# An encoder trunk on eight cores: the order of the even layer's turns, stacked values in the odd layer, and the first loads

## The chip, the cores and the metric

The kernel runs on one Trainium2 chip, on all 8 cores of it, as one launch. The cores don't exchange data. The metric is the time of the slowest core on the device, in microseconds (us), as a median over runs. PE is the matmul engine (TensorE), PEld its weight load, DVE is VectorE, ACT is ScalarE, POOL is GpSimd, SP is SyncE, and a trailing q marks an engine's own instruction queue (SPq issues DMAs).

## The reference

The input x is one sequence of 512 tokens, a grid of 8 rows by 64 columns, with 1024 features, float32. There are two residual layers of a mixer, each followed by a dense SwiGLU layer with 2816 hidden features, and a last RMSNorm.

```python
def reference(x, ...):
    h = x
    # layer 0 (even): z = rmsnorm(h) @ w_in, split in c_q (256), c_kv (128), k_pe (32), q/k/v of mixer B
    #   mixer A: q = rmsnorm(c_q) @ w_q_up, kv = rmsnorm(c_kv) @ w_kv_up, 8 heads, full softmax, rotary key part
    #   mixer B: 8 heads, rotary, three dilated windows joined by their softmax denominators
    h = h + concat(o_a, o_b) @ w_out
    h = h + (silu(rmsnorm(h) @ w_gate) * (rmsnorm(h) @ w_up)) @ w_down
    # layer 1 (odd): 16 heads of 64, each token sees 8 rows x 16 columns of the grid round it
    qkv = rmsnorm(h) @ w_qkv
    s = q @ k.T * 64 ** -0.5 + rpb            # masked outside the window
    h = h + (softmax(s) @ v) @ w_out
    h = h + swiglu(rmsnorm(h))
    return rmsnorm(h)
```

## The kernel before, in words

Each core owns 8 grid columns, 64 tokens (NQ), and computes the even layer for a window of 23 columns, 184 tokens (W), which is all that its own tokens see in the odd layer. Tokens lie along the free dimension and features along the partitions, so an activation is a set of 8 tiles (KT) of 128 x 184; in the even layer keys and values are computed for all 512 tokens.

**Weights** come from memory in chunks of at most 128 x 1024 float32 (512 KB), one DMA each, all issued by SyncE (`load`, L481) in the order of their use. The list `SLOTS` is that order written out, and every engine walks through it: `ckv`, `kpe`, `cq`, `vB`, `vA`, `A`, `B` (even layer's projections), `eo` (its output projection, 8 chunks), `u0` and `d0` (first dense layer, up and down), `c` (odd layer, 24 chunks: keys, queries and values of each of 8 pairs of heads), `oo` (8), `u1` (44), `d1` (22). Each chunk lands in a place of one of eight regions (`CHUNKS_IN`); a region opens at a slot (`OPENS`), and `_places` gives each chunk the place that is free first. SyncE waits until the chunk before it in that place has been used or split. Region LATE opens at the residual norm of the odd layer, when the tiles of the first dense layer are done with.

**Precision.** Most products are made in three or two passes of a reduced float32: `split` on ACT writes a rounded high part (L892) and `split` on DVE the rest (L1171), in a ring of four pairs of tiles, planned ahead in `SPLIT_AT`. `product` makes hi x hi, hi x lo, lo x hi. `pair_product` (L516, L517) streams both parts of an activation behind one weight tile, 368 columns, and then 184 with the low weights.

**Start.** SyncE issues the norm weights (`gain`, L483), then the first chunk and the five parts of x (L487) in between; ACT issues the constants (`cst`: identity, ones, a pair sum). For each of 8 tiles of x ACT writes `xn_hi`, DVE `xn_lo` (L1370), and PE makes three products of 512 columns.

**Even layer.** For each group of three tiles of scores t, PE makes scores, ACT exponentials, DVE reciprocals, POOL the division (`normalise`, L1525), PE turns the tile (L577), ACT or DVE copies it back (`turned`), and PE makes the outputs (L596). After a chunk `A`, ACT copies the keys (`keys_a`, two copies to `kA`), and after query products it copies the swapped halves for the rotary part (`sw`). `eo` (L757) adds over the 8 heads' pairs k for each of 8 output tiles m, in the order `EO_TILES`.

**Dense layer 0.** The norm of its input is a sum of squares on PE (L686), a square root on ACT (`root`, L908), which needs the square root's table, and a reciprocal on DVE. The gate's activation needs another table (L963).

**Odd layer.** For each pair of heads q: 8 pair products of the keys (`K_BANK`), 16 small products of the own tokens' queries (L796), 8 pair products of the values (`V_BANK`). ACT copies the products with the low part (`keys_low`, `values_low`), DVE adds and multiplies with the norm (L1313, L1315, `values_c`), PE turns the values (L619), makes scores (L610), turns the probabilities (L626) and makes the outputs (L639). The lag of each step behind its chunk is `pair_at(s, lag)`, with three slots in a pair.

**End.** `oo`, `u1` and `d1` are computed for the own 64 tokens alone, from unsplit weights, with the tokens as the stationary operand (L671, L672): 64 columns are loaded and 512 stream. There is little work for a chunk of weights.

Of the kernel before, what the change touches and what calls it, by code (L numbers as in the profile page):

```python
# [19 lines left out]
F32 = mybir.dt.float32  # L20
# [23 lines left out]
REST = W - P  # L44
OFF1 = 3 * HD
PTW = OFF1 + W
KC = W // 2
# [16 lines left out]
def _slots():  # L64
# [5 lines left out]
    s += [("c", i) for i in range(24)] + [("oo", i) for i in range(7)] + [None, ("oo", 7)]  # L70
# [11 lines left out]
C0 = AT["c", 0]  # L82
BLOCK_END = [AT["u1", min(8 * b + 7, 2 * FT - 1)] for b in range(BLOCKS)]
WIDTH = {"A": 5 * P, "eo": 8 * P, "u0": 8 * P, "d0": 8 * P, "c": 8 * P, "oo": 8 * P, "u1": 8 * P, "d1": 8 * P}
PHASES = ["ckv", "kpe", "cq", "vB", "vA", "A", "B", "eo", "u0", "d0", "c", "oo", "u1", "d1"]
EO0, U0, CC0, OO0, U1 = [CHUNK[phase, 0] for phase in ("eo", "u0", "c", "oo", "u1")]
# [6 lines left out]
def split_cols(c):  # L93

    phase, i = CHUNKS[c]
    if phase == "A":
        return 4 * P, 5 * P
    if phase in ("ckv", "kpe", "vB", "vA", "u0", "d0") or (phase == "B" and i % 4 < 2) or (phase == "c" and i % 3 != 1):
        return 0, width(c)
    return None  # L100
# [19 lines left out]
OPENS = {NEAR: -1, EARLY: AT["eo", 7] + 2, LATE: AT["d0", FT - 1] + 2, RING1: AT["c", 23] + 1, RING2: AT["c", 23] + 1,  # L120
         LAST: AT["c", 21] + 10, MIDDLE: AT["d0", 0] + 3, TOP: -1}
# [3 lines left out]
def freed(c):  # L125

    if c in WIDE_NO:
        return SLOT_OF[c] - 1
    return SLOT_OF[c] + 1


def _places():
# [4 lines left out]
    for c in range(U0, len(CHUNKS)):  # L137
        first = min(range(len(free)), key=lambda k: free[k])
        _, region, n = free[first]
        found[c] = (region, n)  # L140
        free[first] = (freed(c), region, n)
# [30 lines left out]

LANDINGS = []
# [5 lines left out]

def _split_slot(c):  # L180
# [4 lines left out]
    before, n = raw_before(c), WIDE_NO[c]  # L185
    after = 0 if before is None else SLOT_OF[before] + 2
# [11 lines left out]

X_PARTS = [(0, 1), (1, 2), (2, 4), (4, 6), (6, 8)]
# [6 lines left out]
SUM_AT = {n: i + 1 for i, n in enumerate(["ev", "col", "kv", "q", "f0", "od", "f1"])}  # L206


def build(nc, xT, gains, consts, tabK, tabA, tabB, tabBq, lnc, cmask, bias, fin_rows, streams, out):
    ctx = ExitStack()  # L210
    with ctx:
# [23 lines left out]
        row_sum, row_scale = small[:, 101:102], small[:, 102:103]  # L235

# [41 lines left out]
        with attention:  # L278
# [3 lines left out]
            k_low = allocate(attention, "k_low", [P, W])  # L282
            v_low = allocate(attention, "v_low", [P, W])
            q_rows = allocate(attention, "q_rows", [P, P])
            kC = allocate(attention, "kC", [P, 2, W])
            qC = allocate(attention, "qC", [P, 2, P])
            vT = allocate(attention, "vT", [P, 2, W])
            vC = allocate(attention, "vC", [P, 2, 2 * P])
            pC = allocate(attention, "pC", [P, 2, W])
# [10 lines left out]
        xo = o[:].rearrange("p k w -> p (k w)")[:, S:2 * S].rearrange("p (k n) -> p k n", n=NQ)  # L300
        second_ring = ExitStack()
# [15 lines left out]
        with late:  # L317
# [11 lines left out]
        K_BANK, V_BANK, SC_C, TURN_C, Q_BANK = 0, 2, 4, 5, 6  # L329
        OWN, LAST_NORM, DOWN = (1, 2), 3, 6  # L330
# [9 lines left out]
        chunk_used, ss_done, score_done, pt_done, pv_done, vt_done, eo_done, turned_done, hidden_turned, q_turned = [sem(n) for n in (  # L340
            "chunk_used ss_done score_done pt_done pv_done vt_done eo_done turned_done hidden_turned q_turned").split()]

        w_hi_ready, xn_hi_done, sq_act, root_done, csq_done, cn_hi_done, kpe_low, kpe_act, vA_done, vB_act, kA_done, swap_done, \
            exp_done, pt_act, o_act, xb_act, sqb_done, gate_low_done, silu_done, up_low_done, h_high, k_low_done, q_rows_done, v_low_done, vC_done, ptC_done, oP_act, half_act, y_squared, fin_act, \
            own_silu_done = [sem(n) for n in (
                "w_hi_ready xn_hi_done sq_act root_done csq_done cn_hi_done kpe_low kpe_act vA_done vB_act kA_done swap_done "
                "exp_done pt_act o_act xb_act sqb_done gate_low_done silu_done up_low_done h_high k_low_done q_rows_done v_low_done vC_done ptC_done oP_act half_act y_squared fin_act "
# [4 lines left out]
            h_done, rmsq_done, k_sum, kC_done, q_done, v_sum, vTC_done, oP_dve, half_dve, xP_done, \  # L352
# [3 lines left out]
                "h_done rmsq_done k_sum kC_done q_done v_sum vTC_done oP_dve half_dve xP_done "  # L356
# [12 lines left out]
        def pair_at(s, lag):  # L369

            q, r = divmod(s - lag - C0, 3)
# [63 lines left out]

        def raw_to_split(c):
            a, b = split_cols(c)
# [19 lines left out]
        def _(sp):  # L457
            def load(c):
                place = raw_place(c)[0]
                e = raw_before(c)  # L460
                if e is not None:
                    if split_cols(e) and CHUNKS[e][0] != "A":
# [13 lines left out]
                if e is None and region in (RING1, RING2):  # L476
                    sp.wait_ge(chunk_used, after_chunk("c", 23))
                if e is None and region == LAST:
                    sp.wait_ge(pv_done, 16)
                phase, i = CHUNKS[c]  # L480
                sp.dma_start(raw(c), streams[phase][i]).then_inc(landed[place], 16)  # L481

            sp.dma_start(gain[:], gains).then_inc(gain_landed, 16)  # L483
# [4 lines left out]
            for c in range(3, len(CHUNKS)):  # L488
# [15 lines left out]
        def _(pe):  # L504
# [95 lines left out]
            def turn_queries(q):  # L600
# [3 lines left out]
                mm(ps[:, Q_BANK, P:P + NQ], q_rows[:], pair_sum[:, 0:NQ], start=True, stop=True).then_inc(q_turned, 1)  # L604
# [7 lines left out]
            def values_c(q):  # L612
                pe.wait_ge(vTC_done, q + 1)
                if q:
                    pe.wait_ge(ptC_done, q)
                else:
                    pe.wait_ge(*copied(NT - 1))
                for k in range(2):
                    last = nc.tensor.transpose(ps[0:KC, TURN_C, k * P:(k + 1) * P], vT[:, q % 2, k * KC:(k + 1) * KC], ident)  # L619
# [1117 lines left out]
```

## Time and profile before

| | us |
|---|---|
| median of 3 runs (lowest, highest) | 464.52 (464.02, 464.58) |
| the profiled execution's own time | 463.85 |
| its slowest span, core 7 | 461.8 |
| spans of cores 0 to 7 | 461.7, 461.5, 461.2, 460.7, 461.5, 459.1, 460.4, 461.8 |
| busy in the span: PE, PEld, DVE, ACT, POOL | 434.8, 348.5, 268.8, 227.7, 60.9 |
| moved by DMA | 106.61 MB |

The span runs from the first to the last instruction of a core; the time of an execution is a little longer. The page's busy times are those of core 7. A row of the timeline has the start in us, the duration, the engine, the line, the operation, what it writes and reads, their shapes, how many alike stand together, and in brackets how long the engine had been idle before and what released it ("issue": nothing that the profile shows).

On core 7 the even layer lasts to about 166 us, the first dense layer to 324, the 24 chunks `c` to 382.4, `oo` to 392.5, `u1` from 394.9 to 435.5, `d1` to 456.

### The profile page before, as it was taken

The numbers are of one execution on the slowest core, as the hardware profiler recorded it, in microseconds if no ns is written. First come the engines' busy times: TensorE is split into PE (matmuls) and PEld (weight loads), VectorE is DVE, ScalarE is ACT, GpSimd is POOL, SyncE is SP. The second block draws the span as 40 slices with busy tenths as digits, with TensorE's granted clock in tenths as the row PEclk, the third lists the DMA queues.
The fourth block names the chain that finished last, engine by engine and source line by source line (L and its number), as shares of the span: only waits on it lengthen the run. The fifth ranks groups of instructions, "written<-read, shape, count | busy, mean of one in ns | idle before, by whom it ended". The sixth has DMA issues, their size and how long they took to land.

```text
span 461.5 us, 7348 instructions; the slowest of 8 cores (459.1 to 461.8 us)
## 1 busy us (share of the span) xinstructions
PE 434.8 (94%) x2754; PEld 348.5 (76%) x2754; DVE 268.8 (58%) x447; ACT 227.7 (49%) x406; POOL 60.9 (13%) x66
## 2 busy tenths in 40 slices
PE   2899999998989989999999999999899999899995
PEld 1688877766668979999999999999789994333531
DVE  1978556666544274799988885666657662312101
ACT  3744465756363365667667663555555642401201
POOL 2110413352334000140000000001100000000000
PEclk9999999999999999999999999999999999999999
DMA  8983233110153759999998779977699999999992
GB/s 215 314 275 108 69 97 97 46 46 1 45 152 125 227 193 307 318 354 318 322 366 262 240 224 287 320 222 225 173 309 333 342 320 267 330 341 342 304 335 69
DMA packets 33602, 106.61 MB, mean 231 GB/s; under 512 B 3936, under 2 KB 5728, under 8 KB 33568
## 3 DMA queue, kind: packets, MB, share of 16 engines
q1 hardware_dynamic: 32672, 104.72, 71.6%
q10 hardware_dynamic: 896, 1.44, 1.0%
q8 instruction: 22, 0.36, 0.3%
q14 instruction: 12, 0.10, 0.1%
HBM read 105.88 MB, written 0.26 MB: 230 GB/s over the span
## 4 chain that ended last, share of the span: by engine, by line
PE 83%; ACT 5%; DVE 4%; issue 3%; DMA 2%; POOL 1%; SPq 0%; ACTq 0%; DVEq 0%
PE ps L516 24%; PE ps L671 13%; PE ps L517 10%; PE ps L509 4%; PE ps L510 4%; PE ps L511 4%; PE ps L757 4%; PE ps L577 2%; PE ps L596 2%; PE ps L796 2%; DMA x_all<-in_xT 2%; PE ps L569 2%; ACT w_hi L892 1%; ACT sw L892 1%; PE ps L672 1%
## 5 line engine op out<-in xcount | busy, mean ns | idle before, releaser
L516 PE MATMUL ps<-xb,w_hi 128*128 128x368 f32 x240 | 70.6, 362 | 1.9 <-DVE w_lo L1171 0.9
L516 PE MATMUL ps<-xb,wf_hi 128*128 128x368 f32 x240 | 70.2, 361 | 0.8 <-DVE xb L1275 0.5
L517 PE MATMUL ps<-xb,w_lo 128*128 128x184 f32 x240 | 59.5, 248 | 0.0
L517 PE MATMUL ps<-xb,wf_lo 128*128 128x184 f32 x240 | 59.2, 247 | 0.0
L1171 DVE TENSOR_TENSOR w_lo<-w_raw,w_hi 128x512 fp32r<-128x512 f32 (+2 forms) x36 | 34.5, 962 | 22.6 <-ACT w_hi L892 22.5
L516 PEld LDWEIGHTS ps<-xb,w_hi 128*128 128x128 f32 x240 | 45.2, 188 | 3.0 <-DVE w_lo L1171 1.9
L516 PEld LDWEIGHTS ps<-xb,wf_hi 128*128 128x128 f32 x240 | 45.1, 188 | 1.4 <-DVE xb L1275 0.7
L517 PEld LDWEIGHTS ps<-xb,w_lo 128*128 128x128 f32 x240 | 45.9, 191 | 0.0
L517 PEld LDWEIGHTS ps<-xb,wf_lo 128*128 128x128 f32 x240 | 45.9, 191 | 0.0
L892 ACT ACTIVATE w_hi<-w_raw 128x512 fp32r<-128x512 f32 (+2 forms) x36 | 26.5, 743 | 12.6 <-PE ps L517 6.0
L1171 DVE TENSOR_TENSOR w_lo<-w_early,w_hi 128x1024 fp32r<-128x1024 f32 x21 | 26.4, 1260 | 7.6 <-ACT w_hi L892 7.6
L1525 POOL TENSOR_TENSOR p<-p,small 128x512 f32<-128x512 f32 x24 | 25.7, 1079 | 33.7 <-DVE small L1196 33.7
L1171 DVE TENSOR_TENSOR wf_lo<-w_early,wf_hi 128x1024 fp32r<-128x1024 f32 x22 | 27.4, 1255 | 4.5 <-ACT wf_hi L892 4.5
L509 PE MATMUL ps<-xn_hi,w_hi 128*128 128x512 f32 x40 | 19.7, 492 | 10.1 <-DVE xn_lo L1370 9.9
L516 PE MATMUL ps<-h,w_hi 128*128 128x368 f32 x96 | 27.6, 359 | 0.3 <-DVE w_lo L1171 0.3
L892 ACT ACTIVATE wf_hi<-w_early 128x1024 fp32r<-128x1024 f32 x22 | 22.9, 1051 | 2.7 <-PE ps L517 2.4
L517 PE MATMUL ps<-h,w_lo 128*128 128x184 f32 x96 | 23.8, 248 | 0.0
L892 ACT ACTIVATE w_hi<-w_early 128x1024 fp32r<-128x1024 f32 x21 | 22.0, 1053 | 2.7 <-PE ps L517 2.2
L516 PE MATMUL ps<-h,wf_hi 128*128 128x368 f32 x80 | 22.9, 358 | 0.2 <-DVE wf_lo L1171 0.2
L757 PEld LDWEIGHTS ps<-o,w_raw 128*128 128x128 f32 x128 | 20.1, 190 | 3.9 <-issue 3.9
L757 PE MATMUL ps<-o,w_raw 128*128 128x184 f32 x128 | 21.4, 320 | 1.3 <-issue 0.7
L509 PEld LDWEIGHTS ps<-xn_hi,w_hi 128*128 128x128 f32 x40 | 8.3, 208 | 16.6 <-issue 12.3
(275 smaller groups left out, 993.9 us busy)
## 6 DMA issues: line engine op xcount, KB each, us to landing
w_early<-in_w_u SPq DMA_DIRECT2D x36, 512.0 KB, 15.0
w_early<-in_w_d SPq DMA_DIRECT2D x24, 512.0 KB, 12.2
w_raw<-in_w_u SPq DMA_DIRECT2D x19, 512.0 KB, 10.9
w_early<-in_w_c SPq DMA_DIRECT2D x12, 512.0 KB, 7.1
w_raw<-in_w_d SPq DMA_DIRECT2D x11, 512.0 KB, 9.8
w_late<-in_w_u SPq DMA_DIRECT2D x10, 512.0 KB, 17.2
w_raw<-in_w_B SPq DMA_DIRECT2D x16, 256.0 KB, 2.9
w_raw<-in_w_eo SPq DMA_DIRECT2D x8, 512.0 KB, 4.8
```

Of the source, the lines that this page charges most:

```text
L509: mm(dst, lhs[0], rhs[0], start=first, stop=False, **kw)
L510: mm(dst, lhs[0], rhs[1], start=False, stop=False, **kw)
L511: return mm(dst, lhs[1], rhs[0], start=False, stop=final, **kw)
L516: mm(halves(dst[:, 0:2 * n], n), lhs[0], pair, start=first, stop=False, skip_group_check=True)
L517: return mm(dst[:, 0:n], lhs[1], pair[:, 0, :], start=False, stop=final, skip_group_check=True)
L569: last = mm(dst, qB[:, buf, Q_LO[r]:Q_LO[r] + P], kB[:, buf, :], start=True, stop=True)
L577: last = nc.tensor.transpose(ps[:, PTB + t % 2, k * P:(k + 1) * P], p[:, t % 4, k * P:(k + 1) * P], ident)
L671: mm(ps[0:NQ, bank, 0:n], lhs, w[:, 0:n], start=first, stop=final)
L757: last = mm(ps[:, m // 2, (m % 2) * W:(m % 2 + 1) * W], raw_tile(c, j), o[:, k, :], start=(k == 0 and m % 2 == 0), stop=(k == 7), skip_gro ...
L892: return nc.scalar.activation(out, in_, ACT.Copy, scale=scale)
L1171: return tt(out, full, high.bitcast(F32), sub)
L1525: tt(pu, pu, rden[:, t:t + 1].to_broadcast([P, n]), mul).then_inc(norm_done, 1)
```

## The change

- **Start.** The norm weights' DMA goes to ACT's queue, in place of the constants', which ACT issues after the second tile of x. The high and low parts of the first tile of x, and its three products, are made in two halves of 256 columns.
- **Turns.** On ACT `keys_a` stands ahead of `turned` in a slot, instead of after the splits.
- **Output projection.** `EO_ORDER` puts two tiles of the first chunk last, and makes the last two tiles of the seventh chunk in the eighth chunk's slot.
- **Tables.** ACT evaluates a square root of one column after the last chunk `eo`. The split of the third chunk of `u0` moves to follow the second's.
- **Stacked values.** The 8 value chunks become phase `cv`, ahead of the pairs: the tokens are stationary and the weights of all 16 heads stream, 512 columns at a time. The window's 184 tokens are two groups: 120 (V1) in two banks, with three products; the other 64 with their high and low parts side by side on the partitions, in two more banks, with two products. The norm is applied as a column to each (`norm_column`, `rcol_c`). `values_low`, `values_c` and the turns of the values go. The pairs keep queries (first) and keys, two slots each. `xb`'s low part is stored with its last 64 tokens first.
- **Places.** The value chunks lie in the first eight places of region EARLY, and are split at once there with a stride (`values_raw`); they are freed when the last of them is split. SyncE issues the first five chunks of the pairs ahead of them. `k_low` lies in the tile of the mask, `q_rows` and `qC` in the tile `o`, and the probabilities in the tile of the bias.

The diff, cut to its core:

```diff
-    s += [("c", i) for i in range(24)] + [("oo", i) for i in range(7)] + [None, ("oo", 7)]
+    s += [("cv", k) for k in range(KT)] + [("c", i) for i in range(16)]
+    s += [("oo", i) for i in range(6)] + [None, ("oo", 6), ("oo", 7)]
...
 def freed(c):
+    if CHUNKS[c][0] == "cv":
+        return SLOT_OF[CV_LAST] - 1
...
+        if CHUNKS[c][0] == "cv":
+            first = [(region, n) for _, region, n in free].index((EARLY, CHUNKS[c][1]))
...
+LOADS[_cv:_kq + 5] = [*range(_kq, _kq + 5), *range(_cv, _kq)]
...
+EO_ORDER[0] = [0, 1, 4, 5, 6, 7, 2, 3]
+EO_ORDER[7] = EO_ORDER[6][6:] + EO_ORDER[7]
+EO_ORDER[6] = EO_ORDER[6][:6]
...
-                    if split_cols(e) and CHUNKS[e][0] != "A":
+                    if CHUNKS[e][0] == "cv":
+                        sp.wait_ge(w_lo_ready, SPLIT_NO[CV_LAST] + 1)
+                    elif split_cols(e) and CHUNKS[e][0] != "A":
...
-            sp.dma_start(gain[:], gains).then_inc(gain_landed, 16)
...
+            def norm_column():
+                pe.wait_ge(rms_done, ROOT_AT["od"])
+                mm(ps[0:V1, OB, 2 * P:2 * P + 1], rms_b[:, 0:V1], ident[:, 0:1], start=True, stop=True)
+                for a in (0, HD):
+                    last = mm(ps[a:a + HD, OB, 2 * P + 1:2 * P + 2], rms_b[:, V1:W], ident[:, 0:1], start=True, stop=True)
+                last.then_inc(ss_done, 1)
...
-            def values_c(q):
-                pe.wait_ge(vTC_done, q + 1)
...
-                for k in range(2):
-                    last = nc.tensor.transpose(ps[0:KC, TURN_C, k * P:(k + 1) * P], vT[:, q % 2, k * KC:(k + 1) * KC], ident)
...
                 elif phase == "eo":
                     if i == 0:
-                        pe.wait_ge(swap_done, 8)
-                    for j in range(8):
-                        k, m = EO_TILES[8 * i + j]
+                        pe.wait_ge(swap_done, 7)
+                    for n in EO_ORDER[i]:
+                        k, m = EO_TILES[n]
+                        if i == 0 and m == 2:
+                            pe.wait_ge(swap_done, 8)
...
+                elif phase == "cv":
+                    pe.wait_ge(xb_low, KT + i + 1)
+                    hi, lo = parts(c)
+                    for g in range(2):
+                        w = slice(g * S, (g + 1) * S)
+                        product(ps[0:V1, V_BANK + g, :], (xb[:, i, 0, 0:V1], xb[:, i, 1, NQ:W]), (hi[:, w], lo[:, w]), i == 0, i == KT - 1)
+                        both = xb[:, i, :, :].rearrange("p z n -> p (z n)")[:, V1:W + NQ]
+                        mm(ps[:, V_BANK + 2 + g, :], both, hi[:, w], start=(i == 0), stop=False)
+                        last = mm(ps[:, V_BANK + 2 + g, :], both, lo[:, w], start=False, stop=(i == KT - 1))
...
+                for e in range(c, CV_LAST + 1) if CHUNKS[c] == ("cv", 0) else (c,):
+                    act.wait_ge(landed[raw_place(e)[0]], LANDINGS[e])
...
-                copy(k_low[:], ps[:, K_BANK + q % 2, W:2 * W]).then_inc(k_low_done, 1)
+                copy(k_low[:, V1:W], ps[:, K_BANK[q % 2], W:W + NQ])
+                copy(k_low[:, 0:V1], ps[:, K_BANK[q % 2], W + NQ:2 * W]).then_inc(k_low_done, 1)
...
-            act.dma_start(cst[:, 0:2 * P + NQ], consts).then_inc(cst_landed, 16)
+            act.dma_start(gain[:], gains).then_inc(gain_landed, 16)
             split(0)
             act.wait_ge(gain_landed, 16)
             for k in range(KT):
                 act.wait_ge(x_landed[X_PART[k]], 16)
                 g = GAIN["ev"] + k
-                copy(xn_hi[:, k, :], x_all[:, k, :], gain[:, g:g + 1]).then_inc(xn_hi_done, 1)
+                for a in ((0, S // 2) if k == 0 else (0,)):
+                    b = a + S // 2 if k == 0 else S
+                    copy(xn_hi[:, k, a:b], x_all[:, k, a:b], gain[:, g:g + 1]).then_inc(xn_hi_done, 1)
+                if k == 1:
+                    act.dma_start(cst[:, 0:2 * P + NQ], consts).then_inc(cst_landed, 16)
...
+                if past(s)[0] == "A":
+                    keys_a(past(s)[1])
                 t = tile_at(s, 3)
                 if t is not None and t % 3 != 1:
                     turned(t)
...
+                if past(s) == ("eo", 7):
+                    nc.scalar.activation(row_scale, gain[:, EPS_COL:EPS_COL + 1], ACT.Sqrt)
                 for c in SPLIT_AT.get(s, ()):
-                    split(c)
+                    if c != U0 + 2:
+                        split(c)
+                    if c == U0 + 1:
+                        split(c + 1)
...
-                if phase == "A":
-                    keys_a(i)
...
+                if past(s) == ("cv", 7):
+                    act.wait_ge(chunk_used, after_chunk("cv", 7))
+                    act.wait_ge(odcol_done, 1)
+                    copy(vC[0:V1, 0, :], ps[0:V1, V_BANK, :], rcol_c[0:V1, 0:1]).then_inc(vC_act, 1)
+                    for m in (2, 3):
+                        copy(vC[HD:P, m, :], ps[HD:P, V_BANK + m, :], rcol_c[HD:P, 1:2]).then_inc(vC_act, 1)
```

## Rows read from the trace of the kernel before

**Rows 1.** Time of each core: span, mean granted clock.

```profile
core 0: 461.7 us, clock 0.993
```

**Rows 2.** Core 7 by stretch: busy us, PEclk, DMA share, GB/s.

```profile
382.40:394.90 12.50, 10.77 (x71) 4.28 (x71) 4.03 (x14) 3.40 (x11) 0.49 (x1) 1.00 0.82 254
```

**Rows 3.** Core 0 by stretch, same columns as before.

```profile
334.90:382.40 47.50, 46.74 (x415) 42.51 (x417) 29.21 (x77) 24.71 (x63) 3.45 (x7) 1.00 1.00 325
382.40:394.90 12.50, 10.76 (x72) 4.29 (x74) 4.16 (x14) 3.39 (x11) 0.49 (x1) 1.00 0.96 279
```

**Rows 4.** Timeline of core 7's start: start, us, engine, line.

```profile
0.74 0.39 SPq L483 DMA_DIRECT2D gain<-in_gains  x1
...
15.89 3.27 DVE L1370 SCALAR_TENSOR_TENSOR xn_lo<-x_all,gain,xn_hi 128x512 fp32r<-128x512 f32 x4
```

**Rows 5.** Timeline, core 7, turn of the last A pair.

```profile
108.22 0.60 ACT L892 ACTIVATE pt<-ps 128x512 f32<-128x512 f32 x1 [2.42 <-PE ps L577]
...
109.24 1.18 ACT L892 ACTIVATE kA<-ps 64x512 f32<-64x512 f32 x2
...
110.52 1.49 PE L747 MATMUL ps<-xq,w_raw 128*128 128x184 f32 x8 [1.47 <-issue]
...
115.24 0.66 PE L577 MATMUL ps<-cst,p 128*128 128x128 f32 x4 [0.69 <-POOL p L1525]
```

**Rows 6.** Timeline, core 7, even layer's output projection.

```profile
140.55 1.47 PE L596 MATMUL ps<-pt,vA 128*64 128x184 f32 x16 [0.29 <-issue]
...
165.89 1.33 PE L757 MATMUL ps<-o,w_raw 128*128 128x184 f32 x7 [0.61 <-DVE o L1385]
```

**Rows 7.** Timeline, core 7, root of the first residual norm.

```profile
178.91 1.28 ACT L908 ACT_TABLE_LOAD   x1
...
180.20 0.42 ACT L908 ACTIVATE rms_b<-ps,gain 128x184 f32<-128x184 f32 x1
...
184.29 0.44 PE L516 MATMUL ps<-xb,w_hi 128*128 128x368 f32 x1 [0.88 <-DVE w_lo L1171]
```

**Rows 8.** Timeline of PE, core 7, products of 512 columns.

```profile
30.31 0.39 PE L509 MATMUL ps<-w_hi,xn_hi 128*128 128x512 f32 x1
...
35.00 0.39 PE L511 MATMUL ps<-w_hi,xn_lo 128*128 128x512 f32 x1
```

**Rows 9.** Timeline, core 7, one head pair of the odd layer.

```profile
351.17 0.42 PE L619 MATMUL ps<-cst,vT 128*92 128x128 f32 x2
...
353.74 0.45 PE L639 MATMUL ps<-ptC,vC 92*64 92x64 f32 x8
...
358.35 0.42 PE L619 MATMUL ps<-cst,vT 128*92 128x128 f32 x2
```

**Rows 10.** Timeline, core 7, copies and splits within a pair.

```profile
352.10 1.04 ACT L892 ACTIVATE wf_hi<-w_early 128x1024 fp32r<-128x1024 f32 x1
...
353.18 1.22 DVE L1171 TENSOR_TENSOR wf_lo<-w_early,wf_hi 128x1024 fp32r<-128x1024 f32 x1 [0.79 <-ACT wf_hi L892]
...
356.87 0.32 ACT L892 ACTIVATE k_low<-ps 128x184 f32<-128x184 f32 x1 [1.49 <-PE ps L517]
...
357.80 0.35 DVE L1313 TENSOR_TENSOR kC<-ps,k_low 128x184 f32<-128x184 f32 x1
```

**Rows 11.** Timeline, core 7, PE's waits as the odd layer starts.

```profile
326.21 0.43 PE L516 MATMUL ps<-xb,wf_hi 128*128 128x368 f32 x1 [0.46 <-DVE xb L1275]
...
334.91 0.55 PE L610 MATMUL ps<-kC,qC 128*128 128x184 f32 x2 [1.32 <-issue]
```

**Rows 12.** SyncE's queue, core 7, first loads of region LATE.

```profile
328.99 5.04 SPq L481 DMA_DIRECT2D w_late<-in_w_oo  x8
```

**Rows 13.** Core 0, tile w_raw, 431 to 462: durations, first, last.

```profile
L671 PEld LDWEIGHTS ps<-w_raw,hP x10: 137/137/137, 449.6 to 455.2; 128*64 128x64 f32 x10
...
L481 SPq DMA_DIRECT2D w_raw<-in_w_d x3: 1222/1837/1838, 430.3 to 433.5; - x3
...
DMA to landing us min/median/max: 19.9/20.2/20.5
```

More of the change, by code:

```diff
@@ L137, in _places @@
     for c in range(U0, len(CHUNKS)):
-        first = min(range(len(free)), key=lambda k: free[k])
+        if CHUNKS[c][0] == "cv":
+            first = [(region, n) for _, region, n in free].index((EARLY, CHUNKS[c][1]))
+        else:
+            first = min(range(len(free)), key=lambda k: free[k])
         _, region, n = free[first]
@@ L183, in _split_slot @@
         return max(SLOT_OF[c] - 2, 0)
-    before, n = raw_before(c), WIDE_NO[c]
-    after = 0 if before is None else SLOT_OF[before] + 2
+    before, n = raw_before(CV_LAST if CHUNKS[c][0] == "cv" else c), WIDE_NO[c]
+    after = 0 if before is None else _used_slot(before) + 2
     after = max(after, SLOT_OF[WIDE[n - RING]] + 2 if n >= RING else AT["u0", 0] - 4 + n)
@@ L487, in _ @@
                 sp.dma_start(x_all[:, a:b, :], xT[:, a:b, :]).then_inc(x_landed[n], 16)
-            for c in range(3, len(CHUNKS)):
+            for c in LOADS[3:]:
                 load(c)
@@ L796, in use @@
                             last = mm(ps[h0:h0 + NQ, Q_BANK, 0:P], xo[:, k, :], raw_tile(c, k), start=(k < 2), stop=(k >= KT - 2))
-                    if part == 2 and q >= 2:
-                        pe.wait_ge(v_sum, q - 1)
-                    for k in range(0 if part == 1 else KT):
-                        if i == 0:
-                            pe.wait_ge(xb_low, KT + k + 1)
-                        last = pair_product(ps[:, bank, :], tile(c, k), xb[:, k, :, :], k == 0, k == KT - 1)
+                    else:
+                        if q == 0:
+                            pe.wait_ge(vC_act, 1)
+                        if q == 1:
+                            pe.wait_ge(vC_dve, 1)
+                        if q >= 2:
+                            pe.wait_ge(k_sum, q - 1)
+                        for k in range(KT):
+                            last = pair_product(ps[:, K_BANK[q % 2], :], tile(c, k), xb[:, k, :, :], k == 0, k == KT - 1)
                 elif phase == "oo":
@@ L1274, in residual_low @@
                     dve.wait_ge(xb_act, KT * n + m + 1)
-                    stt(out=dst[:, 1, :], in0=x[:, m, :], scalar=gain[:, g:g + 1], in1=dst[:, 0, :].bitcast(F32), op0=mul, op1=sub
-                        ).then_inc(xb_low, 1)
+                    for a, b, to in ((0, V1, NQ), (V1, W, 0)) if n else ((0, W, 0),):
+                        last = stt(out=dst[:, 1, to:to + b - a], in0=x[:, m, a:b], scalar=gain[:, g:g + 1],
+                                   in1=dst[:, 0, a:b].bitcast(F32), op0=mul, op1=sub)
+                    last.then_inc(xb_low, 1)
             def gate(q):
```

223 lines of the change are left out of this document (114 added, 109 removed).

## The prediction

> **What bounds the kernel now.** I read the cores first, then the page's chain of waits, then the busy time by stretch, then the timeline round each edit. The cores lie close together [rows 1], at 0.993 of the full clock or better, so no core or die stands out, and the clock enters no term. In the chain that ended last, 83% of the span is PE's; the other engines come in only where PE waits. So a saving counts where it shortens PE's stream or takes away one of its waits, until something else arrives last. The busy shares by stretch name that something: from 334.9 us the DMA engines of core 0 are busy 1.00 of the time at 325 GB/s, and still 0.96 of it in the next 12.5 us, while core 7 has 0.82 there [rows 2, 3]. From the odd layer on the weights stream without a gap, and PE must not overtake them.
>
> **The start.** The norm weights' issue (0.39 us on SyncE's queue [rows 4]) goes to ScalarE's queue, the constants follow behind the second input tile, and the first tile is cut in halves. The input's issues move up by 0.39 us, and some 184 KB leave their way, 0.57 us at 325 GB/s; the first half can start the pipeline some 0.3 us sooner. All three together are the top, 1.3 us. Nothing is the bottom: the compressed-key product ends behind four low-part operations of VectorE, 3.27 us in one row without a gap [rows 4], and if their landings do not move, neither do they. I take 0.6. The constants are not read until the first norm, well behind.
>
> **The even layer's turns.** ScalarE's order was turned tile, split, keys (1.18 us for the two copies), swaps; now the keys go ahead of the turned tile. At the last A pair ScalarE had been idle 2.42 us before that tile [rows 5], so the keys move into idle time and the swaps behind them start 1.18 us earlier. PE waited 1.47 us at its query products for this chain, and 0.69 us at the next turn, which hangs on GpSimd behind the swaps. The first wait goes, a part of it comes back in the second (to about 0.95), and the turn starts some 1.2 us earlier: the gain is 1.2; 0.5 (1.18 less 0.69) if that turn's own tile holds it. The other A pairs I put at nothing: there ScalarE has no such gap.
>
> **The output projection.** In its first chunk two tiles move back, so that PE need not wait for the last swap. Behind it comes the product at 140.55, which already waits 0.29 us [rows 6] for the copies after the same swaps: what is saved ahead of it is waited for there, nothing. In the last chunks two tiles of the seventh now fill the slot ahead of the wait of 0.61 us at 165.89. Each is one of the seven products of 1.33 us in that row, 0.19 at most: 0.3 us, between nothing and 0.61.
>
> **The square-root table.** ScalarE's table load for the first residual norm takes 1.28 us at 178.91, and the root itself starts at 180.20, with the load straight ahead of it [rows 7]. It is now done ahead, after the output projection, while ScalarE waits for PE. Behind the root VectorE takes the reciprocal, gates and then splits the chunk for which PE waits 0.88 us at 184.29. 0.88 is the least that goes, 1.28 the most; the chain goes on into the next product, so I take 1.2. The Trainium skill ("ScalarE: Activation LUTs", section "What ACT_TABLE_LOAD costs") has 1283 ns for the load and some 1380 ns of drain beside it, 2.66 us a switch; by it this edit would be worth up to 1.4 us more. The trace agrees on the load, and the 1.29 us from its start to the root's leave no room for a drain behind it.
>
> These four make g = 0.6 + 1.2 + 0.3 + 1.2 = 3.3 us ahead of the odd layer; with all bottoms 1.4, with all tops 4.4.
>
> **The stacked values.** Before, each of the 8 pairs turned its values and multiplied its value chunk: 351.17 to 353.74 is 2.57 us [rows 9], 20.6 in all. These go, and 80 products with 512 moving columns come ahead of the pairs: 8 chunks by 2 halves by 5. The nearest row is the same shape in the even layer: from 30.31 to 35.00 lie 20 of them, 0.2345 each [rows 8], 18.8 us. Six passes of one column turn the norm into columns; nothing and 0.2345 each are the bounds, 0.7 us in the middle. PE's work falls by 20.6 - 19.5 = 1.1 us (0.4 to 1.8). PE's waits at the start of the layer change too: 0.46 us for the low part of the input at 326.21 and 1.32 us at the first scores [rows 11]. The first is covered, as a chunk of the values needs only one of its eight tiles; I leave 1.3 us of start-up for the new loop, so 0.5 comes back: 1.6 us for the stage, 0.5 to 3.
>
> **The new pair.** It is 7.18 us [rows 9] less 2.57, 4.6 us of PE. Against it stands a loop over ScalarE and VectorE in the order of their programs: split 1.04 and 1.22, keys' low parts some 0.5 for two copies (one took 0.32), sum and multiply 0.7 [rows 10]; with queries, minima, exponentials and their copies, similar in size to these, I estimate 4.8 us. It lies just above PE's 4.6 and overlaps in part; this is why I leave 1.3 us.
>
> **New waits.** ScalarE's first split of the values waits for all eight value chunks; behind it in its order stand the other splits of the layer. The key and query chunks of the first pairs are issued ahead of them, 13 loads of SyncE's queue in another order, with the same bytes. The split is due only when PE is near the end of the down projection, and there the queue runs ahead of PE; if that cover were gone, PE would stand for each missing chunk, 1.61 us. SyncE waits for the split of the last value chunk before it reuses any of their eight places. Queued behind it are the loads of the next layer's up projection; the split comes ahead of the first pair, when the eight loads of the output projection (5.04 us of issues [rows 12]) are only being sent, so nothing is lost. GpSimd's clearing of the query tile now waits for the even layer's end, long past: nothing.
>
> So PE alone would gain G = 3.3 + 1.6 = 4.9 us.
>
> **The weights.** Region LATE opens at the residual norm; its first 8 loads are issued from 328.99 us [rows 12]. Behind them stand 74 chunks of 512 KB (8, 44 and 22). On core 0 the last is issued at 433.5 and lands 20.2 us later, at 453.7; PE loads it last at 455.2 [rows 13]: slack 1.5 us. 124.7 us for 74 chunks is 1.69 each; 0.524 MB at 325 GB/s are 1.61. Worked through, the placement rule now gives LATE's first place to the last key chunk, so 75 stand behind the gate: later by 1.65. The gate itself comes behind 20 products of values (4.7 us) instead of one key chunk, the query products and the 0.46 us wait, some 0.5 us later. What comes back is the idle DMA time at 382 to 395 us, where the queue waited for the rings to open: 0.04 of 12.5, 0.5 us, on core 0, and 0.18, 2.25 us, on core 7 [rows 2, 3]. So the last weights come at -g + 1.65 + 0.5 - 0.5 = 1.65 us behind g on core 0, slack 1.5: core 0 can gain no more than g - 0.15 = 3.15. On core 7 it is -0.1, and it does not bind. The cap may lie between g - 0.5 and g + 1.2, as the gate's delay is read from few rows.
>
> **Sum.** The profiled execution took 463.85 us (span 461.8), and the median of the runs is 0.67 above it. 463.85 - 3.15 = 460.7; at the median **461.3**.
>
> **Rivals.**
> Weights do not bind. Then G holds: 464.52 - 4.9 = 459.6. For it: of the two cores looked at, core 7 does not bind at all, and on core 0 the cap rests on 1.65 us of extra streaming against 1.5 us of slack. Against: a share of 1.00 on core 0 leaves nothing to catch up with [rows 3]. The Trainium skill ("DMA: Bandwidth & Descriptors", section "Specifications") has about 358 GB/s of HBM for a core, at which 75 chunks would take 110 us and never bind; the trace has 325 at a share of 1.00. 0.20.
>
> The loop of ScalarE and VectorE sets the pair. Each 0.1 us above 4.6 costs 0.8 us in 8 pairs. At 5.1 us the stage loses 4.0 and gives back 4.9 with it: gain about 1, 463.5. For it: the sum of the loop lies above PE's time already, and VectorE waits for ScalarE inside it (0.79 us before its split [rows 10]). Against: the copies overlap. 0.14.
>
> Gains ahead turn into other waits. Start, turn and table at their bottoms make g = 1.4; then the weights cap the gain at g - 0.5 = 0.9, or less if one more wait closes behind the turn: within 0.2%, some 464.2. For it: two of the four terms are waits that PE meets again a few us later [rows 5, 6]. Against: the table load has no such second wait ahead of its product. 0.10.
>
> Slower: the same loop, but serial, exponentials waiting for minima, minima for scores, scores for the keys' sum, that for the keys' low parts, and those for the split ahead in ScalarE's order. It decides from 4.6 + 4.9 / 8 = 5.2 us; at 5.5 us the pairs cost 7.2 against 4.9, 466.8. 0.06.
>
> That the change does not do what it says I exclude: each step is in the diff and runs on every core.
>
> **How the numbers follow.** The likeliest case has 0.50; its own range, with g from 1.9 to 4.0, is 460.7 to 462.8 (464.52 less g - 0.15). The range for 8 in 10 takes in the free-weights case and most of the pair loop: 459.0 to 463.7. About 0.2% (0.93 us, 463.6 to 465.4) is what a measurement of this kernel tells from no change. Faster: 0.50 + 0.20 + 0.14, 0.84. Same: 0.10. Slower: 0.06.
>
> **What would show it.** In the profile after: the wait of 1.47 us at the A pair's query products gone and the next turn's wait near 0.95; no table load before the first residual root, and no PE wait of 0.88 behind it; 80 products of 512 columns at 0.2345 us ahead of the pairs; pairs of about 4.6 to 4.7 us; the last key chunk's load behind the gate of LATE; the DMA share at 1.00 through 382 to 395; and PE waiting for landed weights in the last chunks on a core like 0, with the last landing near 452. Wrong if the pair takes over 5 us, if PE never waits for weights at the end (then 459.6), or if the start or the turn moves by less than half of what I take.

## The result and the profile after

The changed kernel takes 460.39 us (median of 6), the kernel before 464.55 (median of 6 in the same session); the ratio is 0.9909, with a 95% interval of 0.9888 to 0.9931: 4.2 us faster, 3.2 to 5.2. The forecast was 461.3, faster, in 459.0 to 463.7. The profiled execution took 460.29 us against 463.85, 3.6 less (3.15 forecast). On the chip of the experiments the same kernel gained less: 2.4 us in the mean span of a core.

One execution of the six (521.02 us), and most of those of the experiments, had cores at a lower granted clock, so the times and spans below are of executions or cores at 0.989 of the full clock or more, while the times of single stages ahead of `u1`, which are no longer on the other cores, are of all eight.

The cores of the changed kernel; they answer to [rows 1]:

```profile
core 0: 458.5 us, clock 0.996
...
core 3: 458.1 us, clock 0.997
...
core 7: 455.8 us, clock 0.998
```

Core 7 gained 6.0 us and core 0 only 3.2; 1.8 of core 7's came at the start, where core 0 gained nothing. Where the time went, by the starts of PE's rows at the same places of the program (mean of eight cores; for the second to fourth stage all agree to 0.05):

| stage | before | after | change | forecast |
|---|---|---|---|---|
| start to the first value product | 28.75 | 28.04 | -0.71 | -0.6 |
| to the query products of the last A pair | 81.03 | 79.95 | -1.08 | turns -1.2, projection -0.3 |
| to the output projection | 27.00 | 26.68 | -0.32 | |
| output projection | 31.97 | 32.24 | +0.27 | |
| dense layer 0 | 154.27 | 154.28 | 0 | -1.2 |
| odd layer to the first product of `u1` | 71.1 | 68.8 | -2.3 | -1.6 |
| `u1` | 40.62 | 40.62 | 0 | 0 |
| sum: first product of `d1` | 434.7 | 430.55 | -4.2 | -4.9 |

PE thus arrives 4.2 us earlier at `d1`, and then, on some of the cores, meets what sets the end. The page's chain of waits of the changed kernel (core 0) has DMA with 6% where it had 2%:

```profile
PE 75%; DVE 6%; ACT 6%; DMA 6%; issue 4%; POOL 1%; SPq 1%; ACTq 0%; DVEq 0%
PE ps L551 19%; PE ps L711 10%; PE ps L552 8%; PE ps L544 5%; PE ps L545 5%; PE ps L546 5%; DMA w_late<-in_w_d 4%; PE ps L804 4%; PE ps L612 2%; PE ps L631 2%; DMA x_all<-in_xT 2%; ACT w_hi L950 2%; PE ps L604 2%; ACT sw L950 1%; PE ps L712 1%
```

Its timeline of PE, core 0, at the end (start, us, engine, line, operation, what it writes and reads; in brackets the idle time before and the releaser), with the same core by stretch (columns as in [rows 3]):

```profile
449.47 0.64 PE L711 MATMUL ps<-w_raw,hP 128*64 128x512 f32 x1 [0.20 <-DMA w_raw<-in_w_d]
450.72 0.64 PE L711 MATMUL ps<-w_top,hP 128*64 128x512 f32 x1 [0.17 <-DMA w_top<-in_w_d]
451.98 0.64 PE L711 MATMUL ps<-w_late,hP 128*64 128x512 f32 x1 [0.18 <-DMA w_late<-in_w_d]
...
331.50:376.90 45.40, 44.70 (x375) 39.17 (x373) 25.81 (x66) 21.64 (x63) 2.97 (x6) 1.00 0.99 329
376.90:390.30 13.40, 11.66 (x79) 5.03 (x79) 4.51 (x18) 3.59 (x16) 0.99 (x2) 1.00 1.00 305
```

PE starts its last weight tiles as they land, near 452 us, as forecast; before, the last had some 1.8 us to spare [rows 13]. The idle share at the opening of the rings (0.96 before, [rows 3]) is gone. From the first product of `d1` to the end core 0 takes 27.6 us, cores 2 and 5 take 26.8 and 27.1, and the other five 26.3, as all eight did before. The slowest core without such a wait is core 3, at 458.1 us, so in this profile the wait cost the kernel's time 0.4 us.

The start, core 7, against [rows 4]: the norm weights go by ACT's queue, and the last two operations of the low parts begin at 15.98 with an idle DVE ahead of them, so the landing of x, for which ACT waits, now ends this stage. They end 1.8 us earlier than before on this core (0.7 in the mean):

```profile
0.74 0.41 ACTq L1073 DMA_DIRECT2D gain<-in_gains  x1
...
15.98 1.42 DVE L1423 SCALAR_TENSOR_TENSOR xn_lo<-x_all,gain,xn_hi 128x512 fp32r<-128x512 f32 x2 [1.16 <-ACT xn_hi L950]
```

The turns, core 7, against [rows 5]: PE's wait of 1.47 us before the query products (now at 107.66) is gone, the next turn waits 1.32 instead of 0.69, and an earlier A pair has a new wait of 0.71 at its outputs:

```profile
91.58 1.47 PE L631 MATMUL ps<-pt,vA 128*64 128x184 f32 x16 [0.71 <-issue]
...
107.66 1.41 PE L792 MATMUL ps<-xq,w_raw 128*128 128x184 f32 x8
...
112.94 0.66 PE L612 MATMUL ps<-cst,p 128*128 128x128 f32 x4 [1.32 <-POOL p L1584]
```

The output projection and the table, against [rows 6, 7]:

```profile
138.25 1.47 PE L631 MATMUL ps<-pt,vA 128*64 128x184 f32 x16 [1.25 <-issue]
...
163.59 2.73 PE L804 MATMUL ps<-o,w_raw 128*128 128x184 f32 x16 [0.41 <-DVE o L1438]
...
166.57 0.41 PE L551 MATMUL ps<-xb,w_hi 128*128 128x368 f32 x1 [0.25 <-DVE xb L1336]
...
169.98 1.28 ACT L1120 ACT_TABLE_LOAD   x1
...
171.27 0.20 ACT L1120 ACTIVATE small<-gain 128x1 f32<-128x1 f32 x1
...
176.00 1.23 DVE L1231 TENSOR_TENSOR w_lo<-w_raw,w_hi 128x1024 fp32r<-128x1024 f32 x1 [5.99 <-ACT w_hi L950]
...
176.06 0.42 ACT L967 ACTIVATE rms_b<-ps,gain 128x184 f32<-128x184 f32 x1
...
177.14 1.30 DVE L1240 RECIPROCAL rms_b<-rms_b 128x184 f32<-128x184 f32 x1
...
180.77 0.44 PE L551 MATMUL ps<-xb,w_hi 128*128 128x368 f32 x1 [0.29 <-DVE w_lo L1231]
```

The odd layer, core 7: the first value product, the opening of LATE with the last key chunk's load and SyncE's loads behind it [rows 12], the first query products, and the query products of three neighbouring pairs [rows 9]:

```profile
320.20 0.41 PE L544 MATMUL ps<-wf_hi,xb 128*120 128x512 f32 x1
...
325.73 0.33 SPq L517 DMA_DIRECT2D w_late<-in_w_c  x1
...
326.16 6.21 SPq L517 DMA_DIRECT2D w_late<-in_w_oo  x8
...
340.04 1.09 PE L853 MATMUL ps<-w_raw,o 128*64 128x128 f32 x16
...
356.26 1.09 PE L853 MATMUL ps<-w_early,o 128*64 128x128 f32 x16
...
361.03 1.09 PE L853 MATMUL ps<-w_raw,o 128*64 128x128 f32 x16
...
365.54 0.55 PE L649 MATMUL ps<-kC,o 128*128 128x184 f32 x2 [0.26 <-DVE small L1394]
...
366.02 1.09 PE L853 MATMUL ps<-w_top,o 128*64 128x128 f32 x16
```

The value stage is 340.04 - 320.20 = 19.8 us (19.5 forecast). A pair is 4.77 and then 4.99 us, the latter with a wait of 0.26 in it; the first ones are shorter, as their later steps haven't begun. LATE's first load, now that of the last key chunk, comes 5.53 us after the first product of the odd layer, and came 5.08 us after it before (323.91 to 328.99): the gate opens 0.45 later, 0.5 forecast. The loads of `oo` follow it at 326.16.

### The profile page after: what moved, and what is told of

It reads as the page before. It is cut to its first block, busy times and chain, and to the rows that moved or that the text cites. A ratio compares the mean times of both kernels' runs of the same rounds, so it can differ in the third digit from the quotient of the medians.

```text
span 458.5 us, 7214 instructions; the slowest of 8 cores (455.8 to 458.5 us)
## 1 busy us (share of the span) xinstructions
PE 434.8 (95%) x2699; PEld 345.5 (75%) x2699; DVE 267.0 (58%) x445; ACT 226.0 (49%) x411; POOL 61.1 (13%) x66
## 4 chain that ended last, share of the span: by engine, by line
PE 75%; DVE 6%; ACT 6%; DMA 6%; issue 4%; POOL 1%; SPq 1%; ACTq 0%; DVEq 0%
PE ps L551 19%; PE ps L711 10%; PE ps L552 8%; PE ps L544 5%; PE ps L545 5%; PE ps L546 5%; DMA w_late<-in_w_d 4%; PE ps L804 4%; PE ps L612 2%; PE ps L631 2%; DMA x_all<-in_xT 2%; ACT w_hi L950 2%; PE ps L604 2%; ACT sw L950 1%; PE ps L712 1%
## 5 line engine op out<-in xcount | busy, mean ns | idle before, releaser
L551 PE MATMUL ps<-xb,w_hi 128*128 128x368 f32 x208 | 61.1, 361 | 0.7 <-DVE w_lo L1231 0.3
L551 PE MATMUL ps<-xb,wf_hi 128*128 128x368 f32 x208 | 60.6, 360 | 0.4 <-DVE hid L1359 0.4
L552 PE MATMUL ps<-xb,w_lo 128*128 128x184 f32 x208 | 51.5, 247 | 0.0
L552 PE MATMUL ps<-xb,wf_lo 128*128 128x184 f32 x208 | 51.3, 247 | 0.0
L551 PEld LDWEIGHTS ps<-xb,w_hi 128*128 128x128 f32 x208 | 39.1, 188 | 1.9 <-DVE w_lo L1231 1.3
L551 PEld LDWEIGHTS ps<-xb,wf_hi 128*128 128x128 f32 x208 | 39.1, 188 | 1.2 <-DVE wf_lo L1231 0.8
L552 PEld LDWEIGHTS ps<-xb,wf_lo 128*128 128x128 f32 x208 | 39.8, 191 | 0.0
L552 PEld LDWEIGHTS ps<-xb,w_lo 128*128 128x128 f32 x208 | 39.7, 191 | 0.0
L1231 DVE TENSOR_TENSOR w_lo<-w_early,w_hi 128x1024 fp32r<-128x1024 f32 x24 | 30.0, 1255 | 9.8 <-ACT w_hi L950 9.8
L544 PE MATMUL ps<-xn_hi,w_hi 128*128 128x512 f32 (+1 forms) x41 | 19.9, 485 | 9.7 <-DVE xn_lo L1423 9.6
L1231 DVE TENSOR_TENSOR wf_lo<-w_early,wf_hi 128x1024 fp32r<-128x1024 f32 x22 | 27.4, 1255 | 2.3 <-ACT wf_hi L950 2.3
L551 PE MATMUL ps<-h,w_hi 128*128 128x368 f32 x96 | 27.6, 358 | 0.3 <-DVE w_lo L1231 0.3
L804 PEld LDWEIGHTS ps<-o,w_raw 128*128 128x128 f32 x128 | 20.2, 190 | 2.8 <-issue 2.8
```

The lines of the kernel that those rows point to most:

```text
L544: mm(dst, lhs[0], rhs[0], start=first, stop=False, **kw)
L551: mm(halves(dst[:, 0:2 * n], n), lhs[0], pair, start=first, stop=False, skip_group_check=True)
L552: return mm(dst[:, 0:n], lhs[1], pair[:, 0, :], start=False, stop=final, skip_group_check=True)
L804: last = mm(ps[:, m // 2, (m % 2) * W:(m % 2 + 1) * W], raw_tile(EO0 + n // 8, n % 8), o[:, k, :], start=(k == 0 and m % 2 == 0), stop=(k ...
L1231: return tt(out, full, high.bitcast(F32), sub)
```

## Experiments

Eight kernels ran on one chip in two sessions, the last four on another chip. In both of the first two sessions the kernel before has a mean span of its undisturbed cores of 461.7 us (54 and 46 spans), and it took 464.36 us in its one execution with all eight at full clock. Spans scatter by some 0.9 us, so the mean of some 36 has an uncertainty of at least 0.15 us (an estimate, which takes the spans as independent).

| kernel | mean span (spans) | executions with all cores at full clock, us |
|---|---|---|
| before | 461.7 (54) | 464.36 |
| stacked values alone | 461.4 (38) | 464.37 |
| everything else alone | 459.5 (36) | 463.2, 462.6, 462.5, 462.4 |
| the change, again | 459.3 (34) | 462.8, 462.9 |
| change, masks late | 458.9 (34) | 461.77 |
| change, LATE opened early | 457.1 (38) | 459.82 |
| change, both | 456.3 (48) | 458.87 |
| stacked values alone, LATE opened early | 459.4 (36) | 463.35 |
| table alone | 461.0 (36) | none |

**Stacked values alone.** Start, turns, output projection and table taken back from the changed kernel; the rest is its code.

> The stacked values and their places alone; start, turns, output projection and table as before the change. If the weights set the end: PE's path through the odd layer is 2.3 us shorter, but 75 chunks stand behind a gate that opens 0.9 us later after the down projection, so the last weights land 1.7 to 2.1 us later on a core like 0, with 1.5 us of slack there; no gain, 464.2 to 465.2 us, and waits of PE for the last weights of the down projection on most cores, 1.5 to 3 us each. If the weights don't set the end: faster by 2.3 us, 462.2, without such waits.

Mean span 461.4, 0.3 under before, and 464.37 us against 464.36: no gain that the scatter lets one see. PE's way from the first dense layer to `u1` is 1.6 us shorter (mean 223.7 against 225.3), and at the end PE waits for weights; core 4, timeline of PE:

```profile
453.25 0.64 PE L709 MATMUL ps<-w_top,hP 128*64 128x512 f32 x1 [0.45 <-DMA w_top<-in_w_d]
454.51 0.64 PE L709 MATMUL ps<-w_late,hP 128*64 128x512 f32 x1 [0.18 <-DMA w_late<-in_w_d]
```

**Everything else alone**, on the kernel before.

> Start, turns, output projection and table alone on the kernel before; the odd layer as before. If the stages ahead of the odd layer move PE and the weights' gate together: faster by 2 to 3 us (start 0.7, turn 1.1, the rest 0.8), 461.5 to 462.5, with no wait for the last weights, and the whole gain of the change less 1 to 2 us. If the early gains were lost to the weights as well: 463.5 to 464.5.

2.2 us off the mean span, and 462.4 to 463.2 us, at the upper end of what was expected. The expectation of no wait for the last weights was missed on two cores: PE waits for them on cores 1 and 3, whose last stage is 26.8 and 27.4 us, and the mean of that stage is 26.5 (26.3 without waits), so the weights took 0.2 us here too. With the 0.3 of the stacked values this is 2.4 us, and the whole change on the same chip gave 2.4: what moves the gate counts almost in full, what shortens PE behind it does not.

**LATE opened early.** The changed kernel, in which the first seven loads need only the end of `d0`:

```diff
     region, n = PLACE[c] if c >= U0 else (NEAR, (c - EO0) % CHUNKS_IN[NEAR])
+    if region == LATE:
+        n = (n + 2) % CHUNKS_IN[LATE]
...
-                    sp.wait_ge(ss_done, SUM_AT["od"])
+                    if raw_place(c)[2] < 2 * 8 * P:
+                        sp.wait_ge(ss_done, SUM_AT["od"])
```

> The changed kernel, where region LATE's first two places are used last, so that its first seven loads need the end of the down projection alone and not the residual norm 6 us behind it. If the weights set the end on the slowest cores: the last weights land 2 to 5 us earlier, PE waits for none, the last stage takes 26.3 us from the first product of the down projection to the end on all cores (27.6 on core 0 in the changed kernel), and the kernel is 0.4 to 1 us faster than the changed one, 459.4 to 460.0. If they don't: 460.4 as the changed kernel.

The loads of `oo` start at 322.85 on core 0 (327.56 in the changed kernel), no PE row of `d1` waits for a DMA there, and its last stage is 26.3 us. Mean span 457.1 against 459.3 for the changed kernel on this chip: 2.2 us, more than the 0.4 to 1 expected, as the weights held more cores on this chip. The last stage falls from 28.6 us in the mean (profile of the change, again) to 26.3, which is the whole gain. SyncE's queue, core 0:

```profile
322.85 5.92 SPq L520 DMA_DIRECT2D w_late<-in_w_oo  x8
```

**The same on the stacked values alone.**

> The stacked values alone with the early opening of region LATE. The stacked values alone left the mean span at 461.4 us against 461.7 before. If the weights ate their gain: mean span 459.2 to 459.6 here, 2.1 to 2.5 us under before, and no waits for the last weights. If the stacked values gain nothing for another reason: 461.4 again.

459.4: 2.0 us under the stacked values alone, 2.3 under before. Their gain was there all along, hidden by the weights. The early opening was not tried on the kernel before; that it could not have given these 2.3 us by itself is argued from the profile of the table alone, a kernel with the old odd layer on the same chip, where the last stage is 26.3 us on all undisturbed cores and no weights are waited for.

**The change again**, on the chip of the experiments.

> The changed kernel itself, beside the experiments. The weights' stream of 74 chunks took 119 to 121 us on all cores in its first profile and 121 to 123 us on most cores of the experiments. If the weights set the end and that rate differs from chip to chip: mean span of the cores 458.5 to 459.2 here (457.2 before), last landing 6.2 us before the end on nearly all cores. If the rate was chance of a run: 457.2 again.

459.3, a little over the range expected, against 457.2 in the session of the result. Core 0 by stretch:

```profile
331.50:377.50 46.00, 45.33 (x378) 39.73 (x376) 26.41 (x67) 21.60 (x63) 2.95 (x6) 1.00 1.00 323
```

323 GB/s, where it had 329. From LATE's first load to the last landing it took 124.9 to 126.9 us on the eight cores, 122.3 to 124.8 in the first profile, and the last stage is now 27.7 to 29.7 us on every core. Whether it is the chip or the session isn't settled by two profiles.

**Masks late.** From the first product of the up projection to SyncE's loads of `oo`, the changed kernel took 159.6 to 160.4 us on five cores and 160.9 to 161.2 on cores 1, 3 and 6. Core 3, GpSimd's four mask additions, and what runs beside them:

```profile
191.49 5.45 POOL L1649 TENSOR_TENSOR bt<-cm,bt 128x368 f32<-128x368 f32 x4 [38.85 <-DMA cm<-in_cmask]
...
192.87 2.00 DVE L1231 TENSOR_TENSOR wf_lo<-w_early,wf_hi 128x1024 fp32r<-128x1024 f32 x1
...
194.93 0.43 PE L551 MATMUL ps<-xb,wf_hi 128*128 128x368 f32 x1 [0.68 <-DVE wf_lo L1231]
...
198.08 0.43 PE L551 MATMUL ps<-xb,wf_hi 128*128 128x368 f32 x1 [0.67 <-DVE wf_lo L1231]
```

```diff
-                if phase == "u0" and i in (22, 26, 30, 34):
+                if phase == "d0" and i in (3, 6, 9, 12):
+                    pool.wait_ge(chunk_used, after_chunk("d0", i))
```

> The changed kernel, where GpSimd's four mask additions wait for chunks 3, 6, 9 and 12 of the first down projection instead of running when the mask lands. If they are what delays VectorE's splits at 192 to 198 us on cores 1, 3 and 6 (2.00 us each instead of 1.22, and PE waits 1.5 us): these waits are gone on all cores, and the stage from the first product of the up projection to the loads of region LATE takes 159.6 to 160.0 us on every core; the kernel is 0.3 to 1 us faster, as cores 0, 2 and 5 wait for weights. If the delay has another cause: 161 us stays on some cores.

159.0 to 159.5 us on all eight cores, 0.5 less than expected, as the masks had delayed the other cores too. The same split on core 3 is now short, and PE doesn't wait for it:

```profile
192.78 1.22 DVE L1231 TENSOR_TENSOR wf_lo<-w_early,wf_hi 128x1024 fp32r<-128x1024 f32 x1
```

The mean span falls only 0.4: the last landing lies 6.6 us before the end on every undisturbed core, as it does wherever PE waits for it, so the weights take the rest.

**Both.**

> The changed kernel with the late masks and the early opening of region LATE together. If the two losses are separate and the weights hid the masks' part: mean span of the cores 456.2 to 456.7, slowest 458.0, time 459.0 to 459.7, 1 to 2 us under the changed kernel on the same chip. If the early opening alone holds all of the gain: mean span 457.1, as without the late masks.

456.3, and 458.87 us against 462.8 for the changed kernel and 464.36 for the one before: the fastest version. With the weights out of the way the masks' part shows (0.8 us).

**Table alone.**

> The square root's table ahead and the moved split alone, on the kernel before. If the load's 1.28 us leaves the path: from the first product of the up projection to the loads of LATE 158.2 to 158.8 us where the masks don't meet VectorE's splits (159.2 to 159.5 before), 1.5 us more on a core where they do; mean span 0.3 to 1.2 us under before. If the table's load was covered: 159.4 and no change.

Dense layer 0 takes 153.7 to 153.8 us on four cores and 154.4 to 154.6 on four, mean 154.1 (154.3 before). The mean span fell 0.7, but the start of a core scatters by as much from run to run, so this run alone doesn't price the table.

**Late masks alone, and table with late masks.**

> The late masks alone, on the kernel before. If the masks cost the kernel before nothing and delay VectorE only where the table's edit moves them nearer to the start: 154.1 to 154.4 us for the dense layer, as before. If they cost it as well: 153.7 to 153.9.

> The table ahead, the moved split and the late masks, on the kernel before. The dense layer takes 154.0 to 154.4 us before, 153.7 or 154.5 with the table alone, 153.0 to 153.4 in the changed kernel with late masks. If the table's load is worth 1.1 us and the masks hide it: 153.0 to 153.4 on every core.

Means of dense layer 0: 154.3 before, 153.8 with late masks, 153.35 with both; the two runs below, of the same session and with this layer as before, have 154.3 and 154.7. The masks cost the kernel before at least 0.5 us as well, and the table is worth 0.45, not 1.1. PE's wait behind the root is 0.88 before and 0.29 with the table ahead, and the next wait (0.2 to 0.9) stays.

**Turns alone, output projection's order alone.**

> The keys' copies ahead of the turned tile alone, on the kernel before. From the first value product to the last A pair's query products 81.03 us before, 79.95 in the changed kernel. If the turn is worth what the forecast says: 79.8 to 80.0, and from there to the output projection 27.0 as before. If part of it comes from another edit: 80.4 or more.

> The order of the output projection's tiles alone, on the kernel before. Forecast 0.3 us by the last two chunks. In the changed kernel the stage up to the output projection is 0.33 shorter and the projection 0.26 longer. If both come from this edit: 26.4 to 26.8 us from the last A pair's query products to the projection (27.0 before), 32.1 to 32.3 us for the projection (31.97), net gain 0.1. If the turns are behind one of them: only the other changes.

Turns: -1.08 to the last A pair (79.95), then +0.55 (27.55): 0.53 net. Order: -0.89 (26.11), then +0.27 (32.24): 0.62 net, where 0.1 was expected. Together 1.15, as measured in the change (1.13). Turns alone, timeline of PE, core 7:

```profile
93.22 1.47 PE L596 MATMUL ps<-pt,vA 128*64 128x184 f32 x16 [0.71 <-issue]
...
114.58 0.66 PE L577 MATMUL ps<-cst,p 128*128 128x128 f32 x4 [1.32 <-POOL p L1525]
```

## Why the forecast held, and where its terms did not

**What binds the end: shown, on the chip of the experiments.** The weights cap the gain at that of their gate. Four kernels say it: stacked values alone gain nothing, the rest alone gains nearly what the change gains, and an earlier gate sets the stacked values free, in both kernels, by about what PE's waits in the last stage had cost (28.6 to 26.3 us, and 28.4 to 26.3). In the first profile the stream ran faster, and only three of eight cores lost over 0.3 us to it; there the rival of weights that do not bind was right for the other five. Its 459.6 rested on a PE that is 4.9 us earlier, and PE was 4.2 earlier.

**The number on core 0 came out by luck.** It gained 3.2 us, 3.15 forecast, but the terms of the cap were not what the forecast had. Its first load of LATE, in the kernel before and in the changed one:

```profile
328.89 0.33 SPq L481 DMA_DIRECT2D w_late<-in_w_oo  x1
...
327.13 0.33 SPq L517 DMA_DIRECT2D w_late<-in_w_c  x1
```

| core 0 | forecast | measured |
|---|---|---|
| gain ahead of the odd layer, g | 3.3 | 2.2 |
| gate's delay within the odd layer | 0.5 | 0.45 |
| so the gate opens earlier by | 2.8 | 1.76 |
| first load of LATE to last landing, longer by | 1.15 | 0.36 (124.45 to 124.81) |
| slack used up | 1.5 | 1.8 |
| gain | 3.15 | 3.2 |

So g was 1.1 too high, and the stream and the slack made up for it. In the mean of the cores g was only 1.84; by the forecast's own rule, g less 0.15, the gain would have been 1.7. The forecast's 1.15 was 1.65 for the extra chunk less 0.5 of idle share; the stream grew by 0.8 less than that. On core 7 it took 1.6 us less than before, where 0.6 less was forecast. In a later session it grew by 0.7 in the mean of the undisturbed cores (table alone, 74 chunks, 125.0; the change, 75 chunks, 125.8), so how much of this is the rate of a run isn't separated. The slack was misread: 20.2 in [rows 13] is the median of three landings; the last chunk took 19.9 and landed near 453.4, 1.8 us before its use.

**The median** fell 4.2 (3.2 to 5.2), a little more than the cap of core 0 allowed for; in the later session the same kernel gained 2.4 in the mean span and about 1.5 in single times.

**The start** gave 0.7 in this pair of profiles (0.6 forecast), but 0.3 over fourteen profiles of eight cores, six with the new start and eight with the old, where single cores scatter by 0.8. That the term was met in the first pair is mostly chance.

**The turns were over-priced**: 0.53, not 1.2. Two terms of the step were wrong. "The other A pairs I put at nothing": at an earlier one the outputs now wait 0.71. That the keys, now first, wait for their product there and push the copies behind them is read from the order of the program, and no run separates it. And the wait at the next turn was 1.32, not 0.95. The lower bound of 0.5, for a next turn that doesn't move with the swaps, is where it came out.

**The output projection was under-priced**: 0.62, not 0.3. For the first chunk, "what is saved ahead of it is waited for there, nothing" held, to 0.1: PE gains 0.89 ahead of it, and the product behind it waits 1.25 instead of 0.29, so 0.96 comes back there. The last chunks were mis-sized, at 0.3 with 0.61 as the top: the idle time before the last products shrinks only from 0.61 to 0.41, but that before the dense layer, which the forecast did not count, from 0.87 to 0.25, 0.82 together. The row of before:

```profile
169.50 0.41 PE L516 MATMUL ps<-xb,w_hi 128*128 128x368 f32 x1 [0.87 <-DVE xb L1275]
```

**The table was over-priced**: 0.45 to 0.6, not 1.2, and below the bound of 0.88 that I had called the least. The row of before that shows it, and which I did not weigh, is the reciprocal that takes the root:

```profile
180.65 1.30 DVE L1180 RECIPROCAL rms_b<-rms_b 128x184 f32<-128x184 f32 x1 [0.51 <-ACT rms_b L908]
```

DVE had idled only 0.51 us for the root; until then it was in a split. In the changed kernel the root is ready 1.2 us earlier, relative to the layer's start, and DVE takes it when its split ends at 177.14, 0.58 earlier. The drain of some 1380 ns that the Trainium skill ("ScalarE: Activation LUTs", section "What ACT_TABLE_LOAD costs") adds to the load shows in no row: the load at 169.98 follows the end of the operation ahead of it within 0.05 us, and the next activation begins 1.29 us after the load's start, as before the change. On top of it, on average the masks took back what the table gave.

**The stacked values were under-priced**: 2.3, not 1.6. The value stage was 19.8 (19.5) and the pair 4.8 to 5.0 (4.6), so PE's own stream shrank less than the 1.1 forecast. The waits did the rest. The forecast took away two, 0.46 and 1.32, and gave 1.3 back for a start-up of the new loop. On core 7 a third of 0.77 went as well, which it had not counted:

```profile
342.49 0.55 PE L610 MATMUL ps<-kC,qC 128*128 128x184 f32 x2 [0.77 <-issue]
```

What came back are waits of 0.13, 0.26 and 0.26 at later scores, 0.64 in all, so the waits give 1.9 of the 2.3, which leaves 0.4 for PE's stream. The rival of a loop of ScalarE and VectorE that sets the pair falls: it had 5.1 us a pair and a gain of about 1, and PE waits at most 0.26 in a pair.

**New waits**: none of those named shows in these rows. Missed was a wait that is in no edit: GpSimd's masks, which run when the mask lands, fell on other splits of VectorE than before, and PE waited for two of these on cores 1, 3 and 6, for one on core 5.

## What to carry to other kernels

Price an input that comes earlier by the idle time of the engine that takes it, not by the time of the work that is gone. Ask of each saving whether it lies ahead of or behind the point where the last stream is let go: only what lies ahead moves the end, and one gate opened for a part of its buffers can be worth as much as the arithmetic saved (2.2 and 2.3 us here). Check a forecast term by term: here the total was met by terms that missed in opposite directions. Where the last transfer binds, try each edit with and without that bound, or its gain cannot be seen.

## What the runs showed of the hardware

Beside GpSimd's additions of 368 columns, VectorE's split of 1024 columns takes 2.00 us instead of 1.22, and the additions take 0.97 to 2.06 each; moved to a stage where VectorE has more room, no wait of PE for them shows. The cause within the chip isn't shown by these runs. The same stream of weights at a DMA share of 0.99 to 1.00 ran at 323 GB/s in one session and 329 in another on core 0; the stream of 75 chunks, from its first load to the last landing, took 125.8 and 123.5 us in the mean of the cores, a difference as large as half of this change.
